# The right sides of the matmuls in four blocks read backwards, in place of two interleaved rows

## The edit

The tile of an activation is laid out as four blocks of 72 tokens, 80 words apart, in token order, 24 words into the room; a tile takes 320 words instead of 288. The matmul takes the blocks, and the tokens in each, from the last to the first, and writes its output columns in that same order, so each token lands in the same PSUM column as before. The splits of the activations write the blocks in forward order and read their source contiguously. Counts and sizes of instructions stay.

```diff
         def right_sides(name, tiles, scope=ctx, tail=0):
             room = sb(name, [P, 2 * tiles * TILE + tail], F32R, scope)
-            spread = room[:, 0:2 * tiles * TILE].rearrange("p (t s i) -> p t s i", s=2, i=APART)[:, :, :, 0:NT // 2]
+            spread = room[:, PAD:PAD + 2 * tiles * TILE].rearrange("p (t a b) -> p t a b", a=NT // BLOCK, b=APART)[:, :, :, 0:BLOCK]
             return spread[:, 0:tiles], spread[:, tiles:2 * tiles], room
 
-        def two_rows(row):
-            return row.rearrange("p (i s) -> p s i", s=2)
-
-        def in_pairs(two):
-            return two.rearrange("p s i -> p i s")
-
-        APART = 144
-        TILE = 2 * APART
-        h_hi, h_lo, _ = right_sides("h_hi_and_lo", DT)
+        def blocks(row):
+            return row.rearrange("p (a b) -> p a b", b=BLOCK)
+
+        BLOCK, APART, TILE, PAD = 72, 80, 320, 24
+        h_hi, h_lo, _ = right_sides("h_hi_and_lo", DT, tail=64)
...
-            gu_hi, gu_lo, gu_room = right_sides("gu_hi_and_lo", thirds[0], ffn_scope)
-        o_hi, o_lo, o_room = right_sides("o_hi_and_lo", 16)
+            gu_hi, gu_lo, gu_room = right_sides("gu_hi_and_lo", thirds[0], ffn_scope, tail=PAD)
+        o_hi, o_lo, o_room = right_sides("o_hi_and_lo", 16, tail=PAD)
...
-        key_hi, key_lo = (o_room[:, t * TILE:t * TILE + NT] for t in (5, 16 + 5))
+        key_hi, key_lo = (o_room[:, t * TILE + PAD:t * TILE + PAD + NT] for t in (5, 16 + 5))
...
-                    hi, lo = (in_pairs(t) for t in rhs(k))
+                    hi, lo = (t[:, ::-1, ::-1] for t in rhs(k))
                     b = buf(ph, s)
-                    out = (bank or bank_w[b])[:, 0:NT].rearrange("p (i s) -> p i s", s=2)
+                    out = blocks((bank or bank_w[b])[:, 0:NT])[:, ::-1, ::-1]
                     pe.matmul(out, w_hi[b][:, k, :], hi, start=(k == first_k), stop=False)
                     pe.matmul(out, w_hi[b][:, k, :], lo, start=False, stop=False)
                     mm = pe.matmul(out, w_lo[b][:, k, :], hi, start=False, stop=(k == last_k))
...
-                        act.activation(gu_hi[:, j, :, :], two_rows(gu[:, :]), ACT.Copy).then_inc(guh_rdy, 1)
+                        act.activation(gu_hi[:, j, :, :], blocks(gu[:, :]), ACT.Copy).then_inc(guh_rdy, 1)
...
-                        dve.tensor_tensor(gu_lo[:, j, :, :], two_rows(gu[:, :]), gu_hi[:, j, :, :].bitcast(F32), ALU.subtract).then_inc(gul_rdy, 1)
+                        dve.tensor_tensor(gu_lo[:, j, :, :], blocks(gu[:, :]), gu_hi[:, j, :, :].bitcast(F32), ALU.subtract).then_inc(gul_rdy, 1)
```

More of the change, by code:

```diff
@@ L1069, in h_upper @@
             def h_upper(index, j):
-                act.activation(h_hi[:, j, :, :], two_rows(xT[:, j, :]), ACT.Copy, scale=g_cols[:, bass.ds(j + index * DT, 1)]).then_inc(hhi_rdy, 1)
+                act.activation(h_hi[:, j, :, :], blocks(xT[:, j, :]), ACT.Copy, scale=g_cols[:, bass.ds(j + index * DT, 1)]).then_inc(hhi_rdy, 1)
             def x_norm(index):
@@ L1139, in out_hi @@
                 act.wait_ge(pv_done, U + (3 * p + 3))
-                act.activation(o_hi[:, tile, :, :], two_rows(bank_o[:, 0:NT]), ACT.Copy).then_inc(ohi_rdy, 1)
+                act.activation(o_hi[:, tile, :, :], blocks(bank_o[:, 0:NT]), ACT.Copy).then_inc(ohi_rdy, 1)
             def prep_items(step):
@@ L1379, in h_tile @@
                 dve.wait_ge(hhi_rdy, H + 1)
-                dve.scalar_tensor_tensor(h_lo[:, j, :, :], two_rows(xT[:, j, :]), g_cols[:, bass.ds(j + index * DT, 1)],
+                dve.scalar_tensor_tensor(h_lo[:, j, :, :], blocks(xT[:, j, :]), g_cols[:, bass.ds(j + index * DT, 1)],
                                          h_hi[:, j, :, :].bitcast(F32), ALU.mult, ALU.subtract).then_inc(hlo_rdy, 1)
@@ L1492, in out_lo @@
                 dve.wait_ge(ohi_rdy, body * 2 + (p + 1))
-                dve.tensor_tensor(o_lo[:, tile, :, :], two_rows(bank_o[:, 0:NT]), o_hi[:, tile, :, :].bitcast(F32), ALU.subtract).then_inc(olo_rdy, 1)
+                dve.tensor_tensor(o_lo[:, tile, :, :], blocks(bank_o[:, 0:NT]), o_hi[:, tile, :, :].bitcast(F32), ALU.subtract).then_inc(olo_rdy, 1)
             def attention_pairs(body, splits, reads, tiles, sums, late):
@@ L1619, in lower @@
                     dve.wait_ge(hhi_rdy, t + 1)
-                    dve.scalar_tensor_tensor(h_lo[:, t, :, :], two_rows(xT[:, t, :]), g_cols[:, t:t + 1], h_hi[:, t, :, :].bitcast(F32),
+                    dve.scalar_tensor_tensor(h_lo[:, t, :, :], blocks(xT[:, t, :]), g_cols[:, t:t + 1], h_hi[:, t, :, :].bitcast(F32),
                                              ALU.mult, ALU.subtract).then_inc(hlo_rdy, 1)
```

## The computation

```python
D_MODEL, D_FF = 2048, 5504

def swiglu_ffn(x, g, w_gate, w_up, w_down):
    h = rmsnorm(x, g)
    return (jax.nn.silu(h @ w_gate) * (h @ w_up)) @ w_down

x = x + 0.5 * swiglu_ffn(x, *ffn1)      # for the prompt and the sample
h = rmsnorm(x, norm_gains[1])
z = h @ w_in                            # 37 tiles of 128 columns
x = x + concat(oa, ob, oc) @ w_out      # three kinds of attention on z
x = x + 0.5 * swiglu_ffn(x, *ffn2)
```

## Baseline

| | |
|---|---|
| median of 3 runs | 1932.51 us (1930.98 to 1934.27) |
| time of the profiled execution, and its span | 1932.51 us, 1930.9 us |
| PE busy | 1921.0 us, 99% of the span |
| DVE, ACT, POOL busy | 1169.5 us (61%), 847.5 us (44%), 88.4 us (5%) |
| granted TensorE clock, mean | 0.999 |
| chain that ended last | PE 94%, DVE 4%, ACT 1%, issue 1% |
| lines L605, L606, L607 on that chain | 30% each |
| matmuls of those lines on `o_hi_and_lo` | 256 each, 286 to 289 ns mean |

### Profiler output for the unedited kernel

The page is one execution under the profiler, slowest core; times in us unless marked ns, Lnnn a source line. Parts: engine busy times, 40 slices in busy tenths (PEclk is TensorE's granted clock), DMA queues, the critical chain, the costliest instruction groups (busy, mean ns, idle before and its releaser), DMA issues.

```text
span 1930.9 us, 41909 instructions
## 1 busy us (share of the span) xinstructions
PE 1921.0 (99%) x15805; PEld 1900.4 (98%) x15805; DVE 1169.5 (61%) x1790; ACT 847.5 (44%) x1290; POOL 88.4 (5%) x140
## 2 busy tenths in 40 slices
PE   9999999999999999999999999999999999999999
PEld 8999999999999999999998999999999999999999
DVE  7555545555455566599889866555545555455554
ACT  6443334433344345445668644443334433343332
POOL 0000000000000000023432000000000000000000
PEclk9999999999999999999999999999999999999999
DMA  7555555555555555554553455555555555555564
GB/s 267 175 182 170 184 173 184 181 171 174 193 171 182 174 172 180 185 169 150 162 162 116 137 177 181 185 175 170 183 182 182 175 171 182 190 172 175 175 195 158
DMA packets 101274, 339.96 MB, mean 176 GB/s; under 512 B 12149, under 2 KB 16293, under 8 KB 101200
## 3 DMA queue, kind: packets, MB, share of 16 engines
q1 hardware_dynamic: 95856, 329.41, 52.2%
q0 software_dynamic: 2960, 7.45, 1.4%
q10 hardware_dynamic: 2400, 2.33, 0.3%
HBM read 334.45 MB, written 5.28 MB: 176 GB/s over the span
## 4 chain that ended last, share of the span: by engine, by line
PE 94%; DVE 4%; ACT 1%; issue 1%; DMA 0%; SPq 0%; DVEq 0%; ACTq 0%
PE bank L605 30%; PE bank L606 30%; PE bank L607 30%; DVE w_lo L1371 1%; PE bank L692 1%; PE bank L725 1%; PE bank L707 0%; PE bank L669 0%; DMA raw<-in_w_ffn_gate 0%; DVE s_buf L1452 0%; DVE s_buf L1488 0%; ACT w_hi L1060 0%; ACT s_buf L1117 0%; PE bank L907 0%; DVE nmax L1464 0%
## 5 line engine op out<-in xcount | busy, mean ns | idle before, releaser
L605 PE MATMUL bank<-h_hi_and_lo,w_hi 128*128 128x288 f32 x3344 | 962.5, 288 | 2.4 <-DVE g_act L1395 1.2
L606 PE MATMUL bank<-h_hi_and_lo,w_hi 128*128 128x288 f32 x3344 | 957.4, 286 | 0.0
L607 PE MATMUL bank<-h_hi_and_lo,w_lo 128*128 128x288 f32 x3344 | 957.3, 286 | 0.0
L1371 DVE TENSOR_TENSOR w_lo<-raw,w_hi 128x1024 fp32r<-128x1024 f32 x634 | 729.8, 1191 | 202.0 <-ACT w_hi L1060 201.3
L1060 ACT ACTIVATE w_hi<-raw 128x1024 fp32r<-128x1024 f32 x634 | 616.3, 1019 | 288.8 <-PE bank L607 282.7
L605 PEld LDWEIGHTS bank<-h_hi_and_lo,w_hi 128*128 128x128 f32 x3344 | 632.8, 189 | 7.9 <-issue 3.6
L606 PEld LDWEIGHTS bank<-h_hi_and_lo,w_hi 128*128 128x128 f32 x3344 | 633.0, 189 | 0.2
L607 PEld LDWEIGHTS bank<-h_hi_and_lo,w_lo 128*128 128x128 f32 x3344 | 632.9, 189 | 0.0
L605 PE MATMUL bank<-gu_hi_and_lo,w_hi 128*128 128x288 f32 x1376 | 393.5, 286 | 0.0
L606 PE MATMUL bank<-gu_hi_and_lo,w_hi 128*128 128x288 f32 x1376 | 393.5, 286 | 0.0
L607 PE MATMUL bank<-gu_hi_and_lo,w_lo 128*128 128x288 f32 x1376 | 393.5, 286 | 0.0
(11 more groups left out here) (205 smaller groups left out, 985.2 us busy)
## 6 DMA issues: line engine op xcount, KB each, us to landing
raw<-in_w_ffn_gate SPq DMA_DIRECT2D x168, 512.0 KB, 4.5
raw<-in_w_ffn_up SPq DMA_DIRECT2D x168, 512.0 KB, 4.6
raw<-in_w_ffn_down SPq DMA_DIRECT2D x96, 512.0 KB, 3.8
raw<-in_w_in SPq DMA_DIRECT2D x74, 512.0 KB, 4.7
raw<-in_w_ffn_down SPq DMA_DIRECT2D x64, 384.0 KB, 4.2
raw<-in_w_out SPq DMA_DIRECT2D x32, 512.0 KB, 4.5
raw<-in_w_ffn_down SPq DMA_DIRECT2D x32, 448.0 KB, 4.4
bias_rev<-bias_vectors POOLq DMA_DIRECT2D x11, 256.0 KB, 4.8
```

The costliest lines, as they stand in the source:

```text
L605: pe.matmul(out, w_hi[b][:, k, :], hi, start=(k == first_k), stop=False)
L606: pe.matmul(out, w_hi[b][:, k, :], lo, start=False, stop=False)
L607: mm = pe.matmul(out, w_lo[b][:, k, :], hi, start=False, stop=(k == last_k))
L1371: dve.tensor_tensor(w_lo[b][:, k, :], raw_tile(ph, j, s)[:, k, :], w_hi[b][:, k, :].bitcast(F32), ALU.subtract)\
```

## Timing with the edit

Slower: a run takes 5.5% more time than it did.

The changed kernel takes 2038.33 us (median of 4 runs, 2037.7 to 2039.73) against 1932.5 us before: a ratio of 1.0547, 95% interval 1.0533 to 1.0562. It is 105.8 us slower.

The account below looks back on a forecast made before the run. TensorE was taken to bound the kernel, 14,928 matmuls at 122.4 ns being 1827 of 1931 us. Winning 0.55 ns on each, 8 us, and about nothing from the splits gave 1924 us, range 1900 to 1950 us.

Parts of the forecast that it names:

- What bounds the kernel: Weight-tile matmuls: TensorE bounds the kernel wherever the change acts; 14,928 x 122.4 ns is 1827 of the 1931 us.
- a gap that an order of reading can close: Between matmuls on TensorE: 2.4 ns over the 120.0 ns of 288 columns, at most 35 us to win.
- The step that failed: Moving operand's reading in SBUF: runs touch fewer places than hops, so 0.55 ns x 14,928 = 8 us are won.
- The rival that came true: Matmul stream: contiguous runs cost some 8 ns each, 119 us added, 2052 us; little weight, chance of slower overall 0.27.
- The small terms: Gated-product splits, 472 ns on ScalarE and 459 ns on VectorE: may drop some 30 ns, worth about nothing in time.

## Review

### Why the prediction was wrong

**The main cause.** The change takes away the order of reading the moving operand, two places in turn column by column, that runs at 122.5 ns a matmul from start to start, and puts in its place four blocks read backwards, which run at 130.0 ns. 14,928 matmuls x 7.5 ns are 112.0 us; 5.0 us come back elsewhere on TensorE, and the spans differ by 107.0 us (2037.9 and 1930.9). That it is the reading of SBUF was shown in the layout of the kernel before, by changing one thing at a time and leaving the splits as they were. One contiguous run backwards instead of the two rows took 132.9 ns whether PSUM was written forwards or backwards. The two rows with only PSUM written backwards stayed at 122.5 ns.

**The forecast** was 1924 us, 8 us faster, with 0.45 for faster and 0.27 for slower. The kernel took 2038.33 us, 105.8 us slower.

**What bounds the kernel was read rightly.** TensorE sets the time, its granted clock is 1.00, and per matmul only about 2.4 ns over the 120.0 ns of 288 columns could be won. The exact distance was 122.5 ns, in every stretch without waits; the forecast's 122.4 came from the count of a window, which also holds matmuls that began before it. None of the orders of reading tried here went below 122.5 ns, so none of them had anything to win, and what was taken for a gap that an order of reading can close was the lowest that these runs show. The Trainium skill, "TensorE: Matmul & The Clock Gate", section "Back-to-back issue gap", gives N / 2.4 + 2.5 ns for a matmul of N columns taken by itself at the full clock, and says that streams of loads and matmuls depart from it; for 288 columns that is an estimated 122.5 ns. The trace of before, a stream with one weight load for each matmul, agrees with the formula to the tenth.

**The step that failed** was the one from fewer places to less time: runs of neighbouring columns touch fewer separate places in SBUF than hops between two rows do, so a fifth to a quarter of the 2.4 ns would go. No row stood behind it, and it has the wrong sign: 0.55 ns less was forecast for each matmul, and 7.5 ns more came. Nor does the time go by the number of places elsewhere. In the changed layout read forwards a matmul took 133.3 ns (2086.14 us), and from the four blocks in turn 153.3 ns (2385.8 us). One contiguous run in the old layout took 132.1 to 133.3 ns. Two places in turn took 122.5 ns at every distance tried from 1 to 288 words, but for 122.7 at 2.

**The rival that came true had been seen.** The two matmuls on the squares of the keys, which read 288 contiguous columns, start 130 and 140 ns before the next in the timeline of before. The prediction made 8 ns a matmul of that, 2052 us in all, and then gave it little weight because their neighbours and their stationary tile differ. The two distances are 8 and 18 ns over its 122.4 ns, so the 8 is the lower of them; by the unrounded starts they are 134 and 133 ns, 11 ns over 122.5. That is what reading the blocks forwards cost (10.8 ns); backwards it cost 7.5 ns. So the rows had the sign right, and that 8 ns came so near to the measured 7.5 ns is in part luck. The trace of before holds four more such pairs, whose second matmuls start 131 to 132 ns before the next (their first ones, behind transposes, 215 to 216 ns). These were the only `float32r` rows in the trace that showed contiguous reading at the full clock, and they weighed less than an argument without rows.

**The small terms.** The split of the gated product on ScalarE fell from 472 to 446 ns, about the 30 ns forecast; on VectorE, which was to gain as much, it stayed at 459 ns. TensorE waits almost nowhere (4.5 us in all in the trace of after, 7.3 us before), so neither shows in the time, as forecast.

**Rivals that fell.** The backwards direction: blocks read forwards were slower still, 133.3 against 130.0 ns. The layout, with its offset and distances: in the old layout one contiguous run forwards also took 132.1 to 133.3 ns. Moving columns meeting the load of the next weights: with 32 weight columns instead of 128 the blocks read backwards stayed at 130.0 ns. Contention with other engines or with DMA: in one and the same stage, under the same loads and splits, weight tiles multiplied with one contiguous run took 132.1 to 132.9 ns and their neighbours with two places in turn 122.5 ns.

**What stays open.** Why two places in turn run at the full rate and one run does not is not shown; the runs tell which forms are fast, not what in the reading makes them so. One thing more the two kernels' own traces show: in short stretches at a granted clock of 0.50 (1.2 GHz) both forms start 240 ns apart, and 288 columns at that clock are 240.0 ns. So the difference was there at the full clock only. The windows are of the kernel before, with two places in turn, and of the changed one, with four blocks backwards:

```profile
1021.00:1024.00 3.00, 3.00 (x14) 0.50 0.61 187
10.40:12.50 2.10, 2.10 (x10) 0.50 1.04 416
```

A loss that comes once for each weight load, whatever its width, is not ruled out. For the four blocks themselves reading and writing were only turned together; that the writing has no part was shown with one run and with two places. Nor is it settled why four blocks backwards (130.0 ns) are some 3 ns better than one run backwards (132.9 ns).

### What to carry to other kernels

Here the matmul already started at its columns divided by the clock plus 2.5 ns, in every stretch alike, and every change of its access pattern that was tried won nothing or lost. Where a distance is as steady as that, ask first what row shows that the rest can be won at all. Look in the trace for instructions that already have the new pattern, however few, and let their distances from start to start carry the sign of the forecast rather than an argument on addresses. Before changing the order in which a 4-byte moving operand is read, measure the few candidates side by side in one kernel, by weight tile: here they differed by a factor of two with the same instructions and the same clock.

### What the runs showed of the hardware that was not expected

- A `float32r` matmul of 288 columns takes 122.5 ns from start to start when its columns come from two places in turn, at any of the distances tried from 1 to 288 words (122.7 ns at 2), and 132 to 133 ns from one contiguous run. Four places in turn take 153 to 154 ns, six 166.7, eight 247.8, runs of two columns from two places 185.6, every second word 257.1.
- The Trainium skill, "SBUF — State Buffer", section "Door 1: The DMA port swizzle (why `[64,N]` ≈ `[32,N]`)", says that accesses in sequence to the same 16-byte line run at full bandwidth and that each step to another line costs. The measurement differs for this operand, and it decides: two places 288 words apart, another line for every column, ran at 122.5 ns, and the contiguous run did not. Four to eight places do lose, as that sentence would have it; every second word, two to each line, loses most (257.1 ns).
- At a granted clock of 0.50 the two places in turn and the four blocks backwards both took 240 ns; at 1.00 they took 122.5 and 130.0 ns.
- Direction and place of the writing in PSUM made no difference here: forwards, backwards, or in runs of two to two places, 122.5 ns with two places read in turn and 132.0 to 132.9 ns with one run.
- Weight columns 4 words apart instead of contiguous raised a matmul to 236 ns with the moving columns in four blocks read backwards (130.0 ns before) and to 233.3 ns with two places in turn (122.5 ns before).
